# Router product of the output projections: router weights stationary in three column groups, partial sums folded by a second product

## The diff under test

The router weights are padded with zeros to 32 columns and become the stationary operand, the turned rows (128 columns) the moving one. The eight products of a tile go to three column groups in turn, so PSUM receives three partial sums of 32x128 in the first three quarters of its partitions, in the bank that held the turned tile. ScalarE copies the 96x128 block to SBUF, and one product with three stacked 32x32 identities adds the three and gives the logits in their old layout. The turn of tile t also waits until the partial sums of tile t-2 have been copied. VectorE clears the padded weights first, and one small constant is loaded. `mix_out_norm` is changed in the same way.

```diff
+        parts = ...sbuf_tensor(f"router_parts{book.count}", [3 * 32, 2, P], F32)
+        folded = ...sbuf_tensor(f"router_folded{book.count}", [3 * 32, 32], F32)
...
+            sp.wait_ge(blank, 1)
+            sp.dma_start(w_route[:, :, 0:EXPERTS], A["w_router"][mine]).then_inc(route_in, 16)
+            sp.dma_start(folded[:, :], A["folded"]).then_inc(route_in, 16)
...
             def turn_tile(t):
                 if t >= 2:
                     pe.wait_ge(turned_read, 2 * (t - 1))
+                    pe.wait_ge(parts_read, t - 1)
...
             def route_tile(t):
                 for k in range(KD):
-                    last = nc.tensor.matmul(ps[:, 7, 32 * t:32 * t + EXPERTS], turned[:, t % 2, k, :], w_route[:, k, :],
-                                            start=(k == 0), stop=(k == KD - 1))
-                last.then_inc(routed, 1)
+                    g = k % 3
+                    last = nc.tensor.matmul(ps[32 * g:32 * g + 32, 3 + 2 * (t % 2), 0:P], w_route[:, k, :],
+                                            turned[:, t % 2, k, :], start=(k < 3), stop=(k + 3 >= KD),
+                                            skip_group_check=True)
+                last.then_inc(parted, 1)
+
+            def fold_tile(t):
+                pe.wait_ge(parts_read, t + 1)
+                nc.tensor.matmul(ps[:, 7, 32 * t:32 * t + 32], parts[:, t % 2, :], folded[:, :],
+                                 start=True, stop=True).then_inc(routed, 1)
...
                 if h == 1 and t >= 3:
                     route_tile(t - 3)
+                if h == 1 and t >= 4:
+                    fold_tile(t - 4)
             turn_tile(T - 2)
             route_tile(T - 3)
+            fold_tile(T - 4)
             turn_tile(T - 1)
             route_tile(T - 2)
+            fold_tile(T - 3)
             route_tile(T - 1)
+            fold_tile(T - 2)
+            fold_tile(T - 1)
...
+            def keep_parts(t):
+                act.wait_ge(parted, t + 1)
+                if t >= 2:
+                    act.wait_ge(routed, t - 1)
+                nc.scalar.activation(parts[:, t % 2, :], ps[0:3 * 32, 3 + 2 * (t % 2), 0:P],
+                                     ACT.Copy).then_inc(parts_read, 1)
...
+            nc.vector.memset(w_route[:, :, :], 0.0).then_inc(blank, 1)
...
+    out["folded"] = np.concatenate([np.eye(32, dtype=f)] * 3)
```

More of the change, by code:

```diff
@@ L1416, in mix_out_square @@
                                    "low_ready", "gained", "full", "read", "squares", "means", "roots", "dve_steps",
-                                   "normed", "turned_full", "turned_read", "routed", "kept0", "kept1", "kept2", "kept3",
+                                   "normed", "turned_full", "turned_read", "parted", "parts_read", "routed", "blank", "kept0", "kept1", "kept2", "kept3",
                                    "stored") as (
@@ L1421, in mix_out_square @@
             route_in, high_ready, low_ready, gained, full, read, squares,
-            means, roots, steps, normed, turned_full, turned_read, routed, kept0, kept1, kept2, kept3, stored):
+            means, roots, steps, normed, turned_full, turned_read, parted, parts_read, routed, blank,
+            kept0, kept1, kept2, kept3, stored):
         w_in = [None, None, w_in2, w_in3]
@@ L1429, in mix_out_square @@
         turned = ctx.enter_context(nc.sbuf_tensor(f"turned_rows{book.count}", [P, 2, KD, P], F32))
-        w_route = ctx.enter_context(nc.sbuf_tensor(f"w_router{book.count}", [P, KD, EXPERTS], F32))
+        w_route = ctx.enter_context(nc.sbuf_tensor(f"w_router{book.count}", [P, KD, 32], F32))
+        parts = ctx.enter_context(nc.sbuf_tensor(f"router_parts{book.count}", [3 * 32, 2, P], F32))
+        folded = ctx.enter_context(nc.sbuf_tensor(f"router_folded{book.count}", [3 * 32, 32], F32))
         weights = A["w_out_2"][mine]
@@ L1447, in _ @@
                 sp.dma_start(rows[:, t, :], A["residual_rows"][:, t, :]).then_inc(rows_in[t], 16)
-            sp.dma_start(w_route[:, :, :], A["w_router"][mine]).then_inc(route_in, 16)
+            sp.wait_ge(blank, 1)
+            sp.dma_start(w_route[:, :, 0:EXPERTS], A["w_router"][mine]).then_inc(route_in, 16)
+            sp.dma_start(folded[:, :], A["folded"]).then_inc(route_in, 16)
             for t in range(T):
@@ L1563, in keep_turned @@
                 if t >= 2:
-                    act.wait_ge(routed, t - 1)
+                    act.wait_ge(parted, t - 1)
                 for c in range(2):
@@ L1593, in _ @@
                     keep_turned(t - 2)
+                if t >= 3:
+                    keep_parts(t - 3)
             root_of(T - 1)
             keep_turned(T - 2)
+            keep_parts(T - 3)
             keep_turned(T - 1)
+            keep_parts(T - 2)
+            keep_parts(T - 1)
         @block.vector
@@ L1647, in _ @@
                 if g == T:
-                    dve.wait_ge(route_in, 16)
-                    nc.vector.tensor_tensor(w_route[:, :, :], w_route[:, :, :], spread(gain, [P, KD, EXPERTS]),
+                    dve.wait_ge(route_in, 32)
+                    nc.vector.tensor_tensor(w_route[:, :, 0:EXPERTS], w_route[:, :, 0:EXPERTS], spread(gain, [P, KD, EXPERTS]),
                                             ALU.mult).then_inc(gained, 1)
@@ L1679, in mix_out_norm @@
                                    "low_ready", "full", "read", "moments", "roots", "dve_steps", "normed",
-                                   "turned_full", "turned_read", "routed", "route_in", "stored") as (
+                                   "turned_full", "turned_read", "parted", "parts_read", "routed", "blank", "route_in",
+                                   "stored") as (
             block, w_in0, w_in1, w_in2, w_in3, rows_in0, rows_in1, rows_in2, rows_in3, rows_in4, rows_in5, rows_in6,
             rows_in7, split_full, split_high, split_low, consts_in, high_ready, low_ready, full, read, moments, roots,
-            steps, normed, turned_full, turned_read, routed, route_in, stored):
+            steps, normed, turned_full, turned_read, parted, parts_read, routed, blank, route_in, stored):
         w_in = [w_in0, w_in1, w_in2, w_in3]
@@ L1689, in mix_out_norm @@
         turned = ctx.enter_context(nc.sbuf_tensor("turned_tiles", [P, 2, KD, P], F32))
-        w_route = ctx.enter_context(nc.sbuf_tensor("w_route", [P, KD, W], F32))
+        w_route = ctx.enter_context(nc.sbuf_tensor("w_route", [P, KD, 32], F32))
+        parts = ctx.enter_context(nc.sbuf_tensor("router_parts", [3 * 32, 2, P], F32))
+        folded = ctx.enter_context(nc.sbuf_tensor("router_folded", [3 * 32, 32], F32))
         bias = ctx.enter_context(nc.sbuf_tensor("b_route", [P, W], F32))
@@ L1713, in _ @@
             sp.dma_start(shift[:, :], shift_from).then_inc(consts_in, 16)
-            sp.dma_start(w_route[:, :, :], A["w_route"]).then_inc(route_in, 16)
+            sp.wait_ge(blank, 1)
+            sp.dma_start(w_route[:, :, 0:W], A["w_route"]).then_inc(route_in, 16)
+            sp.dma_start(folded[:, :], A["folded"]).then_inc(route_in, 16)
             sp.dma_start(bias[:, :], A["b_route"].broadcast_to([P, W])).then_inc(route_in, 16)
@@ L1736, in route_tile, with fold_tile @@
                 if t == 0:
-                    pe.wait_ge(route_in, 32)
+                    pe.wait_ge(route_in, 48)
                 pe.wait_ge(turned_read, 2 * t + 2)
                 for k in range(KD):
-                    last = nc.tensor.matmul(ps[:, 7, 32 * t:32 * t + W], turned[:, t % 2, k, :], w_route[:, k, :],
-                                            start=(k == 0), stop=(k == KD - 1))
-                last.then_inc(routed, 1)
+                    g = k % 3
+                    last = nc.tensor.matmul(ps[32 * g:32 * g + 32, 3 + 2 * (t % 2), 0:P], w_route[:, k, :],
+                                            turned[:, t % 2, k, :], start=(k < 3), stop=(k + 3 >= KD),
+                                            skip_group_check=True)
+                last.then_inc(parted, 1)
+            def fold_tile(t):
+                pe.wait_ge(parts_read, t + 1)
+                nc.tensor.matmul(ps[:, 7, 32 * t:32 * t + 32], parts[:, t % 2, :], folded[:, :],
+                                 start=True, stop=True).then_inc(routed, 1)
             def split_tile(t):
@@ L1878, in _ @@
             norm(T - 1)
-            dve.wait_ge(route_in, 32)
+            dve.wait_ge(route_in, 48)
             dve.wait_ge(routed, T)
```

## The program it belongs to

```python
# first block, once
mixed = jnp.einsum('bse,ed->bsd', jnp.concatenate([att, ssd], -1), w_out[l])
x = layer_norm(ALPHA * x + mixed, ln1_g[l], ln1_b[l])
# in hier_moe, with h = x: 4 + 16 = 20 columns
p_group = jax.nn.softmax((h @ w_rg + b_rg).astype(f32), -1)
e_logits = (h @ w_re + b_re)
...
# second block, twice
h = h + o @ w_out[l]
h = h + expert_choice_ffn(rms_norm(h, ffn_norm[l]), w_router[l], ...)
# in expert_choice_ffn: 16 columns
aff = jax.nn.softmax((xn @ w_router).astype(jnp.float32), axis=-1)
```

## Baseline

| what | value |
|---|---|
| median of three runs | 3704.17 us (3702.64 to 3704.63) |
| profiled execution: span | 3696.6 us |
| profiled execution: TensorE busy | 3395.2 us (92%) |
| VectorE, ScalarE busy | 2611.2 us (71%), 2064.5 us (56%) |
| router products of the two layers (L1478) | 256 matmul instructions for 128 products |
| router products of the first block (L1740) | 128 matmul instructions for 64 products |
| granted TensorE clock, 1700 to 1736 us (second half of a projection, second block) | 1.00 |
| granted TensorE clock, 652 to 660 us (end of the projection stage, first block) | 0.50 |
| ScalarE copy of one turned half tile, 128x512 | 0.54 us |

### Its profile

One profiled execution on the slowest core, in us unless ns is written; L12 is line 12 of the kernel. 1 busy time (PEld: TensorE's weight loads), 2 busy tenths in 40 slices (PEclk: granted clock), 3 DMA queues, 4 the chain that ended last, 5 costly groups with the idle time before them and its releaser, 6 DMA issues. The chain is left out here.

```text
span 3696.6 us, 53818 instructions
## 1 busy us (share of the span) xinstructions
PE 3395.2 (92%) x18624; PEld 2593.7 (70%) x18624; DVE 2611.2 (71%) x4213; ACT 2064.5 (56%) x3299; POOL 374.7 (10%) x300
## 2 busy tenths in 40 slices
PE   8999989699969998998699999899989995999996
PEld 5444668577748764877588888788648784888885
DVE  3996755688762376663899999632766638999996
ACT  2663551488731475552477777523755524777674
POOL 0012000122121002000011111010020000111110
PEclk9999899799989999999899999999999997999998
DMA  3000011767261101013699999611010136999997
GB/s 147 23 1 3 2 69 70 295 257 270 100 230 42 46 10 44 2 60 141 233 396 379 384 390 379 253 43 46 2 52 1 54 117 240 388 380 394 380 381 285
DMA packets 115346, 645.96 MB, mean 175 GB/s; under 512 B 14048, under 2 KB 17120, under 8 KB 62944
## 3 DMA queue, kind: packets, MB, share of 16 engines
q1 hardware_dynamic: 94720, 569.15, 39.3%
q0 software_dynamic: 15984, 58.20, 5.3%
q10 hardware_dynamic: 4464, 16.25, 1.1%
HBM read 581.17 MB, written 62.39 MB: 174 GB/s over the span
## 5 line engine op out<-in xcount | busy, mean ns | idle before, releaser
L3375 DVE TENSOR_TENSOR low_ring<-mix,high_ring 128x2048 fp32r<-128x2048 f32 x256 | 576.7, 2284 | 41.4 <-ACT high_ring L3324 41.4
L3324 ACT ACTIVATE high_ring<-mix 128x2048 fp32r<-128x2048 f32 x256 | 477.0, 1931 | 80.3 <-PEq L141 80.3
L3263 PE MATMUL ps<-high_ring,x_high 128*128 128x512 f32 x1024 | 409.0, 399 | 8.5 <-DVE low_ring L3375 5.5
L3265 PE MATMUL ps<-high_ring,x_low 128*128 128x512 f32 x1024 | 399.6, 390 | 0.0
L3264 PE MATMUL ps<-low_ring,x_high 128*128 128x512 f32 x1024 | 399.2, 390 | 0.0
L3375 DVE TENSOR_TENSOR low_ring<-more_raw,high_ring 128x2048 fp32r<-128x2048 f32 x128 | 290.1, 2286 | 24.6 <-ACT high_ring L3324 24.6
L3324 ACT ACTIVATE high_ring<-more_raw 128x2048 fp32r<-128x2048 f32 x128 | 246.3, 1924 | 0.0
L3263 PEld LDWEIGHTS ps<-high_ring,x_high 128*128 128x128 f32 x1024 | 192.2, 188 | 71.3 <-DVE low_ring L3375 18.3
L3265 PEld LDWEIGHTS ps<-high_ring,x_low 128*128 128x128 f32 x1024 | 192.2, 188 | 41.6
L3264 PEld LDWEIGHTS ps<-low_ring,x_high 128*128 128x128 f32 x1024 | 192.5, 188 | 37.4
L3263 PE MATMUL ps<-high_ring,h_high 128*128 128x512 f32 x512 | 205.5, 401 | 0.0
(11 more groups left out here) (506 smaller groups left out, 8091.1 us busy)
## 6 DMA issues: line engine op xcount, KB each, us to landing
mix<-in_expert_units SPq DMA_DIRECT2D x256, 1024.0 KB, 7.6
more_raw<-in_expert_units SPq DMA_DIRECT2D x128, 1024.0 KB, 8.6
raw_experts<-in_expert_units SPq DMA_DIRECT2D x16, 3072.0 KB, 11.5
expert_out<-out ACTq DMA_DIRECT2D x31, 512.0 KB, 2.6
qk_body<-residual SPq DMA_DIRECT2D x16, 512.0 KB, 7.0
mix<-in_w_turned SPq DMA_DIRECT2D x16, 512.0 KB, 4.1
qk_tail<-in_w_out SPq DMA_DIRECT2D x8, 1024.0 KB, 8.2
mix<-residual SPq DMA_DIRECT2D x16, 512.0 KB, 3.3
```

What stands on the lines that cost most here:

```text
L3263: nc.tensor.matmul(ps[:, bank, :], left_high, high, start=first, stop=False)
L3265: return nc.tensor.matmul(ps[:, bank, :], left_low, high, start=False, stop=final)
L3324: nc.scalar.activation(w_high[:, n % RING, :], raw[n % RAW_UNITS], ACT.Copy).then_inc(high_ready, 1)
L3375: nc.vector.tensor_tensor(w_low[:, n % RING, :], raw[n % RAW_UNITS], w_high[:, n % RING, :].bitcast(F32), ALU.subtract).then_inc(low_ready, 1)
```

## On the chip

Change in run time: -0.54%.

| what | before | changed |
|---|---|---|
| median | 3704.17 us (5 runs, 3699.06 to 3717.38) | 3683.95 us (5 runs, 3676.72 to 3693.22) |
| ratio, 95% interval | | 0.9946 (0.9932 to 0.9959) |
| profiled execution, span | 3696.6 us | 3691.4 us |
| TensorE busy | 3395.2 us | 3382.4 us |
| projection stage, first block | 134.60 us | 127.42 us |

The account below looks back on a forecast made before the run. TensorE, never idle in each projection's second half except awaiting the norm, was taken as the limit. Gains of 4.2 + 1.8 + 2.0 = 8 us, or 13 to 14 with better overlap, became 9.5: 3694.7 us, range 3687 to 3703.

Parts of the forecast that it names:

- TensorE is the limit in the second half of a projection, and the last tile's saving there is hidden: Second half of each projection: TensorE never idles, so savings shorten the kernel, except beside the last products, awaiting the norm.
- Router products 1.07 us a tile, 0.133 per product whatever the number of groups: Each tile's eight router products: about 1.07 us, read from two-group rows; sixteen passes took 1.70 us before.
- the two passes of one product hold up the next group: Router products: a product's two passes share a group and follow each other, giving 0.133 us per product.
- its other case: Router passes: three groups overlap better than two, 0.045 to 0.05 us a pass, total gain 13 to 14 us.
- The fold costs 0.21 us: After a tile's router products: the fold is two full-width passes, 0.21 us, leaving a net saving of 0.35 us a tile.
- End of a stage in the second block: net 0.9 us: Last turn to logits: three router products save 1.9 us, folds and copies cost about 1.0; net 0.9, twice.
- End of the first block's stage: net 2 us, all at half clock: Last two tiles: 6.85 us at half clock should become 4.3; copies and folds return a good part, net 2.
- Sum: Whole kernel: 4.2 from tiles, 1.8 from second-block ends, 2.0 from the first block, 8 us; likeliest put at 9.5.
- The strongest opposite case, groups that do not overlap, 3710 us: Router passes stay at 1.70 us a tile; fold and copies are pure addition, 3710 us; chance of slower 0.07.

## Review

### Why the prediction was too small

The forecast was a gain of 9.5 us, at most 17; measured are 20 us. The direction was right, and the overlap of column groups, which it counted on, is the main cause, but it is larger than forecast. With all products in one group, and the copy and fold kept, the kernel took 3705.5 us, as much as before; with three groups 3683.95 us. A tile's sixteen router passes (a float32 product is two matmul instructions, here called passes) took 1.86 us in one group and 0.78 us in three. The second cause is a stretch of half clock that became shorter.

- **TensorE is the limit in the second half of a projection, and the last tile's saving there is hidden.** Right. The interval from tile to tile shrank by 0.62 us, nearly all of the 0.68 us that router passes and fold gained, and the wait for the norm at the end grew (from 0.47 to 1.28 us in the second block, from 2.67 to 3.25 in the first).
- **Router products 1.07 us a tile, 0.133 per product whatever the number of groups.** This step failed: the number of groups counts. The forecast had read 0.133 per product from twelve passes in 0.80 us in the attention's two groups. The trace of the kernel before had the same operation with other counts, start to start:

```profile
1272.57 0.66 PE L364 MATMUL ps<-turned,feats 128*64 128x128 f32 x8
1273.16 0.33 PE L374 MATMUL ps<-ident,pair_out 128*128 128x128 f32 x1
...
1328.59 1.09 PE L364 MATMUL ps<-turned,feats 128*64 128x128 f32 x16
1329.62 0.33 PE L374 MATMUL ps<-ident,pair_out 128*128 128x128 f32 x1
```

Eight passes take 0.59 us and sixteen 1.03: 0.11 for a step in which both groups do one pass, and 0.15 on top. For sixteen passes in two groups the forecast's 1.07 us was therefore nearly right; what it missed is that a third group shares the steps too. With three groups at 6, 6 and 4 passes there are 6 steps, 6 x 0.11 + 0.15 = 0.81 us; measured 0.78. One group needs 16 steps, 1.91; measured 1.86. The forecast also had the two passes of one product hold up the next group; the starts of the passes come in threes, 0.11 us apart:

```
after the first three: .982 .989 .996 | 1.092 1.098 1.105 | 1.201 1.207 1.214 | 1.310 1.317 | 1.419 1.426   (us + 1715)
```

With the products given to one group after the other instead of in rotation, a tile still took only 1.05 us, so a group can start while passes queued earlier for another one wait. The forecast had named the better overlap, 0.045 to 0.05 us a pass, as its other case (measured: 0.78 / 16 = 0.049), with 13 to 14 us in all, but settled near the lower one.
- **The fold costs 0.21 us.** Close: 0.24. Together with the above, a tile saves 0.62 us instead of 0.35 (the first one, which has no fold behind it, 0.85), and the four that count 2.7 us per stage instead of 1.4. Over three stages that is 3.9 us more than forecast.
- **End of a stage in the second block: net 0.9 us.** Measured 1.5 from the second last turn to the logits, 1.3 and 1.4 by what the whole stages gained beyond their loops. Three router products save 3 x 0.92 = 2.8 us, not 1.9. Folds, copies and their waits take back about 1.6, not 1.0, and the change also avoids about 0.3 us of half clock: in the kernel before, the clock fell 1.0 us ahead of the end of this stage. (The 0.3 is 7.61 us less the 7.26 that the old form, padded to 64 columns, took there at full clock; the 1.6 is what is left.) So two errors partly cancelled here. One of the waits: the norm was ready at 1733.13 us, the copy of the partial sums at 1733.27, the turn began at 1733.41.
- **End of the first block's stage: net 2 us, all at half clock.** This is the other step that failed. The stretch shrank from 12.7 to 7.5 us. The forecast carried the half clock over to the new form. It lasted 3.4 us in all five profiles in which this stage has the router weights stationary, one of them with a single group. In all three in which the turned rows are stationary it lasted to the end of the stage, also where the weights were padded to 64 columns. So it goes with the swapped form as a whole (swap, copy and fold), not with the groups; which part of that form brings the clock back is not shown. The same stretch at full clock takes 7.3 us in the old form and 6.1 in the new (both read in the second block, the old one with the weights padded to 64 columns), so the clock gave back about (12.7 - 7.3) - (7.5 - 6.1) = 4.0 us.
- **Sum.** 8.1 in the loops, 1.3 and 1.4 at the two ends in the second block, 4.5 in the first: 15.2 us by stages, where the forecast added up 8 and settled on 9.5.
- **The rest.** The medians differ by 20.2 us, and by 27 in a second series (ratio 0.9922, 0.9896 to 0.9948); the stages give 15 to 16 in both profiles of the changed kernel. Part of this lies in the one profile of the kernel before: its execution took 3698.4 us, 5.8 less than the median. Against it, every variant gained more by its median than by its three stages, by 3.9 to 6.6 us in the first profile of the changed kernel and the variants with one group, with one group after the other, with the gap filled, and with 64 moving columns. The kernel with one group shows it as well, so the rest does not come from the column groups. The granted clock has a part in it: of 31 executions of the kernel before, the shortest took 3696.1 us at a mean clock of 0.958 and the longest 3712.6 us at 0.954, while the ten of the changed kernel have 0.958 to 0.960. One such loss was seen: in one of eight profiled old-form stages of the second block the clock fell 13.6 us ahead of the end instead of 1 or not at all, and the stage took 134.2 instead of 128.0 us; in the eight such stages with the router weights stationary this did not occur. With the change in the first block alone, the kernel gained 7.3 us, and its stage was 7.2 to 7.9 us shorter. How often the kernel before has such a fall was not measured, so where the last 5 us come from stays open.
- **The strongest opposite case, groups that do not overlap, 3710 us.** It did not come. Forced by putting all into one group, the three stages were 7.8 us longer together than before, and the median was 3705.5 us.

### What to carry to other kernels

Do not carry a time per product from two column groups to three. Look for the same operation with another count: two counts separate the time of a step from the fixed cost, and the steps to expect are the passes of the fullest group. When a product has few output columns, making them the stationary operand paid here only with its contraction spread over several column groups, and best with the groups used in rotation. Where a stretch runs at half clock, do not take for granted that another form of the same work will run at half clock too.

### What the hardware showed that was not expected

- With three groups of 32 stationary columns and 128 moving ones, three float32 passes start within 0.014 us and the next three 0.11 us after them. Two groups of 64 had the same step.
- A group queued behind six passes of another began after three of them (0.25 us), and the third group 0.25 us after that.
- A TensorE that is never idle can still run at half clock: in the kernel before, 11.6 us at 1.2 GHz at the end of the first block's stage, TensorE busy in 11.64 of the last 12 us; and after the idle gap ahead of it was filled with transposes, still the last 5.4 us. With the operands swapped the full clock was back after 3.4 us.
- The Trainium skill, "TensorE: Matmul & The Clock Gate", section "HAM oscillation — how this bites in real kernels", puts a lower clock in the middle of a kernel down to idle gaps, in its example waits of 3 to 5 us for a transfer. The trace agrees in part: a wait of 2.67 us stood ahead of one fall. In the second block of the kernel before the clock fell too, after a wait of only 0.47 us that had ended 6.6 us earlier; that fall does not fit, and the measurement decides.
